# A hybrid decoder layer on eight cores: 64x64 matmuls of both heads grouped, VectorE's dense reads placed behind the recurrence's sums and casts, two value buffers

## The chip, the cores and the metric

One Trainium2 chip, all eight cores, one launch. Every core takes one prompt of 2048 tokens and 16 of the 128 samples of 8 tokens; all weights are the same on each. The time is that of the slowest core in device microseconds.

## The reference

```
xn = RMSNorm(x);  p = xn @ w_in                      # 13,440 columns in one projection
y_conv = B * conv3(C * h) * silu(g_conv)
r,k,v,decay,a from token-shifted columns; kk = k/|k| by head
S = S*decay - (S kk)(kk a)^T + v k^T;  o = S r       # per token, 16 heads of 64x64
y_rwkv = (groupnorm(o) + (sum r k r_k) v) * silu(g_rwkv)
y_mem  = softmax(q K_mem^T / 16) V_mem * silu(g_mem) # 4 heads, 256 memory tokens
h = x + (sum_i sigmoid(m_i) * (y_i @ w_branch_i)) @ w_out;  y = RMSNorm_final(h)
```

The prompt starts from empty states and its memory keys and values come from mem_prompt; the samples have caches of keys, values, conv, shift and matrix states, and all new states are outputs.

## The kernel before, in words

The prompt goes through in four passes (p = 0 to 3) of 512 tokens, the samples (128 tokens) beside passes 0 and 2. Two kinds of work run beside each other on every engine.

**The recurrence** is cut into 72 units: a pair of heads (j, 128 channels) by 256 tokens, or by the 128 tokens of samples. A unit has a *round* of 20 places in the plan's own time (24 for samples). These plan times are only sort keys. In a unit, four chunks of 64 tokens are turned into small matrices. `scan_head` builds them (transposes; products into SBK), then runs six doubling stages (k = 0 to 5) for the two heads h: eight matmuls of 64x64 on head 0 into bank ps4 (PE), a cast of X and Y back to tile XZY (ScalarE, L194), a sum Z into XZY (VectorE, L205), and the same for head 1 in ps5. Stage k stands at `3.4 + 1.25 k`. `scan` then goes through the four chunks in order (`chain_at(c) = 11.8 + 1.8 c`): U = M0 WT + LV X (PE, bank ps3), cast of U (VectorE, L214), the state product M and the output O (PE, ps6 and ps7), the new state M0 or Mtmp (VectorE). `prep` of the next unit projects its r and k (part rk, 16 matmuls of 128x256), then v and its gate (part vg, four quarters of four), mixes them with the previous token (VectorE, L208: r, k, v, gs) and makes w, rn, A, T, B; `post` of the unit before normalises its output.

**The dense work** (conv, memory heads, merge, out, 128x512 matmuls into banks ps0 and ps1 in turn) is laid out by `Plan`: keys such as ("cv", p, j, "C") or ("mm", p, h, "den") take places of two matmuls each from the list `OPEN`, 30 in a round. A bank's next key waits until the key two before is read. ScalarE reads H, q, the gates and the scores; VectorE reads C, G, B, the memory gates, the sum of exponents (`den`, four reciprocals of 128 columns straight from the bank), the products o0 and o1, and the merge products. The conv's two later taps are VectorE's (`conv`, s_dense<-s_dense,s_vecs), its first tap and the last products are GpSimd's.

Each engine's program is a set of generators, one for a piece of work. They yield a plan time before each instruction; `in_order` merges them by that time, so an engine's queue is strictly in the order of these numbers, whoever waits:

```
def in_order(streams):
    heap = []
    for q, it in enumerate(streams):
        z = next(it, None)
        ...
    while heap:
        z, q = heap[0]
        z = next(streams[q], None)
```

Samples' attention (`attend`, rounds 9 to 14): per sample b two loads of 512 KB from GpSimd's queue, keys into two buffers, values into one (`Vc`), then transposes k0 and k1, scores s, and `do` (sum and products), with `do` of b-1 between k1 and s of b. The weights come through a ring of 7 slots, issued on GpSimd's queue in the order of first use, each when the slot's last user is done. By rounds the dense work is: conv and memory heads of pass 0 in 0 to 9, attention 10 to 13, none in 14 to 16, merge of pass 0 in 17 to 23, pass 1 in 24 to 31, its merge 33 to 39, pass 2 in 40 to 46, none in 47 to 55, merge of pass 2 in 56 to 65, pass 3 and its merge to the end.

## Time and profile before

| | |
|---|---|
| median of three runs | 2710.72 us (2710.38 to 2713.29) |
| the profiled execution | 2713.28 us |
| its span, slowest core (7) | 2712.2 us |
| spans of the eight cores | 2703.5 to 2712.2 us |
| TensorE matmul busy | 2205.0 us (81%), 21611 instructions |
| TensorE weight load | 1194.2 us (44%) |
| VectorE | 1432.6 us (53%), 3534 |
| ScalarE | 1256.2 us (46%), 3109 |
| GpSimd | 823.9 us (30%), 1534 |
| mean granted TensorE clock, core 7 | 0.860 |
| chain that ended last | TensorE 57%, VectorE 18%, ScalarE 12%, issue 7%, DMA 3% |

Busy shares are means over stretches with different limits. A granted clock of 1 is 2.4 GHz, of 0.5 is 1.2 GHz; a mean between them is a mixture of the two. In a timeline a row's duration is from its first start to the modelled end of its last matmul, so that the next row's start can lie before it: the starts are what is to be compared.

### The profile page before, as it was taken

The page shows a single profiled execution, that of the slowest core. Times are in us where ns is not written, and L with a number is a line of the kernel's source. Part 1 is how long each engine was busy: PE and PEld are TensorE (multiplying, and loading weights), DVE is VectorE, ACT ScalarE, POOL GpSimd, SP SyncE. Part 2 cuts the span into 40 slices and gives each one's busy share as a digit, 9 for nine tenths or more (in the row PEclk, how much of TensorE's full clock was granted, in tenths as well). Part 3 has the DMA queues.
Part 4 walks back from the last instruction along what each step waited for, and adds up shares of the span by engine and source line. Part 5 has one row for each costly group of instructions (what it writes and reads, how often), then busy time and mean ns, then how long its engine had stood idle before and what let it go on. Part 6 is the DMA issues. An engine that isn't in the chain of part 4 may idle for free.

```text
span 2712.2 us, 56064 instructions; the slowest of 8 cores (2703.5 to 2712.2 us)
## 1 busy us (share of the span) xinstructions
PE 2205.0 (81%) x21611; PEld 1194.2 (44%) x21611; DVE 1432.6 (53%) x3534; ACT 1256.2 (46%) x3109; POOL 823.9 (30%) x1534
## 2 busy tenths in 40 slices
PE   3787788777899988887889788767679999888898
PEld 2454444554444534333445333334444545533344
DVE  2555555434455565555556655565554545556542
ACT  2444444555555545444445443344444545544422
POOL 1322233332233222333343322322222333223232
PEclk8998898666899888998999878886658999878999
DMA  6357323772344363332545533331123333343476
GB/s 140 62 87 141 71 40 61 122 115 33 53 82 80 54 140 55 63 63 49 117 80 103 118 60 63 63 56 23 26 38 65 64 66 68 72 92 58 76 147 127
DMA packets 94829, 209.80 MB, mean 77 GB/s; under 512 B 40521, under 2 KB 42722, under 8 KB 94534
## 3 DMA queue, kind: packets, MB, share of 16 engines
q0 software_dynamic: 49744, 165.96, 37.3%
q1 hardware_dynamic: 44822, 40.26, 5.4%
q8 instruction: 175, 2.87, 0.4%
q14 instruction: 88, 0.72, 0.1%
HBM read 356.30 MB, written 15.82 MB: 137 GB/s over the span
## 4 chain that ended last, share of the span: by engine, by line
PE 57%; DVE 18%; ACT 12%; issue 7%; DMA 3%; POOL 2%; DVEq 0%; ACTq 0%; SPq 0%; POOLq 0%
PE ps L185 53%; PE ps L188 4%; ACT L191 3%; DVE s_dense L208 3%; DMA s_R<-cv 2%; ACT s_mb L191 2%; ACT s_XZY L194 2%; DVE s_dense L217 1%; ACT s_dense L191 1%; DVE s_XZY L205 1%; DVE s_M L201 1%; DVE s_xt L208 1%; DVE s_k L208 1%; ACT s_rn L191 1%; DVE s_s L211 1%
## 5 line engine op out<-in xcount | busy, mean ns | idle before, releaser
L185 PE MATMUL ps<-s_xnT,s_ring 128*128 128x512 bf16 (+1 forms) x4384 | 1009.4, 364 | 89.1 <-DVE s_k L208 56.3
L185 PEld LDWEIGHTS ps<-s_xnT,s_ring 128*128 128x128 bf16 x4384 | 388.7, 104 | 346.4 <-issue 111.5
L194 ACT CAST s_XZY<-ps 128x256 bf16<-128x256 f32 (+2 forms) x816 | 269.0, 334 | 372.0 <-PE ps L185 368.8
L224 POOL DMA_DIRECT2D s_ring<-wall x284 | 163.5, 577 | 749.3 <-PE ps L185 718.5
L205 DVE TENSOR_TENSOR s_XZY<-ps,s_XZY 128x128 bf16<-128x128 f32 (+1 forms) x672 | 189.1, 284 | 207.4 <-ACT s_XZY L194 195.6
L191 ACT ACT_TABLE_LOAD x153 | 196.3, 1283 | 196.3 <-PE ps L185 173.9
L185 PE MATMUL ps<-s_XZY 64*64 64x64 bf16 (+1 forms) x4704 | 228.2, 216 | 62.2 <-DVE s_XZY L205 52.3
L185 PEld LDWEIGHTS ps<-s_XZY 64*64 64x64 bf16 x4704 | 145.0, 113 | 249.6 <-DVE s_XZY L205 124.4
L191 ACT ACTIVATE s_dense<-ps 128x512 f32<-128x512 f32 (+1 forms) x208 | 120.7, 583 | 244.2 <-PE ps L185 242.3
L208 DVE SCALAR_TENSOR_TENSOR s_dense<-s_dense,ps 128x512 f32<-128x512 f32 (+2 forms) x176 | 116.7, 663 | 209.6 <-PE ps L185 117.0
L208 DVE SCALAR_TENSOR_TENSOR s_r<-ps,s_omu,s_mb 128x256 f32<-128x256 f32 x64 | 30.9, 484 | 197.6 <-ACT s_mb L191 167.5
L185 PE MATMUL ps<-s_U,s_tok 64*64 64x64 bf16 (+1 forms) x512 | 60.3, 232 | 76.4 <-DVE s_U L214 76.0
L191 ACT ACTIVATE s_Mst<-s_Mtmp,s_EB 128x64 f32<-128x64 f32 x128 | 44.8, 350 | 158.5 <-DVE s_Mtmp L205 158.4
L214 DVE CAST s_U<-ps 64x128 bf16<-64x128 f32 x272 | 75.8, 281 | 78.4 <-PE ps L185 74.7
L205 POOL TENSOR_TENSOR s_yR<-s_ot,s_gs 128x256 bf16<-128x256 f32 x64 | 46.8, 731 | 231.5 <-DVE s_ot L208 231.4
L191 ACT ACTIVATE s_mb<-ps,s_vecs 128x256 f32<-128x256 f32 x192 | 93.7, 488 | 28.7 <-PE ps L185 28.3
L185 PEld LDWEIGHTS ps<-s_U,s_tok 64*64 64x64 bf16 (+1 forms) x512 | 29.6, 113 | 172.0 <-DVE s_U L214 116.7
L185 PE MATMUL ps<-s_M,s_WT 128*64 128x128 bf16 x256 | 67.6, 264 | 44.5 <-DVE s_M L201 22.8
L205 POOL TENSOR_TENSOR s_w<-s_w,s_k 128x256 f32<-128x256 f32 (+1 forms) x72 | 50.0, 694 | 161.4 <-DVE s_k L208 161.3
L205 DVE TENSOR_TENSOR s_SBK<-ps,s_m 128x512 bf16<-128x512 f32 x128 | 82.4, 684 | 27.3 <-PE ps L185 27.1
L205 DVE TENSOR_TENSOR s_M<-ps,s_Mst 64x64 bf16<-64x64 f32 x256 | 56.4, 220 | 71.7 <-PE ps L185 68.3
L205 POOL TENSOR_TENSOR s_dense<-s_dense 128x512 f32<-128x512 f32 (+2 forms) x72 | 74.6, 1037 | 47.3 <-DVE s_dense L208 46.4
(245 smaller groups left out, 4286.1 us busy)
## 6 DMA issues: line engine op xcount, KB each, us to landing
s_ring<-wall POOLq DMA_DIRECT2D x284, 512.0 KB, 5.7
s_xt<-xall SPq DMA_DIRECT2D x34, 512.0 KB, 9.7
y<-s_xt SPq DMA_DIRECT2D x17, 512.0 KB, 2.7
s_R<-ck POOLq DMA_DIRECT2D x16, 512.0 KB, 6.4
s_R<-cv POOLq DMA_DIRECT2D x16, 512.0 KB, 6.4
s_R<-swkv SPq DMA_DIRECT2D x16, 256.0 KB, 4.9
wkvs<-s_R SPq DMA_DIRECT2D x16, 256.0 KB, 4.7
s_xt<-mem SPq DMA_DIRECT2D x2, 512.0 KB, 14.0
```

The lines of the kernel that those rows point to most:

```text
L185: return self.put(self.e.matmul(out, lhsT, rhs, start=start, stop=stop))
L188: return self.put(self.e.transpose(out, in_, ident))
L191: return self.put(self.e.activation(out=out, in_=in_, func=func, **kw))
L194: return self.put(self.e.copy(out=out, in_=in_))
L201: return self.put(self.e.tensor_scalar(out=out, in0=in0, scalar1=s1, scalar2=None, op0=op0))
L205: return self.put(self.e.tensor_tensor(out=out, in0=in0, in1=in1, op=op))
L208: return self.put(self.e.scalar_tensor_tensor(out=out, in0=in0, scalar=s, in1=in1, op0=op0, op1=op1))
L211: return self.put(self.e.tensor_tensor_scan(out=out, data0=d0, data1=d1, initial=0.0, op0=ALU.mult, op1=ALU.add))
L214: return self.put(self.e.tensor_copy(out=out, in_=in_))
L217: return self.put(self.e.reciprocal(out=out, in_=in_))
L224: return self.e.dma_start(out=out, in_=in_)
```

## The change

**TensorE, stages.** Dense places between the two heads' matmuls are gone: `OPEN` has none, two or one *after* a stage, and the four quarters of vg move from 5.0, 6.2, 7.45, 8.7 to 6.8, 8.05, 9.3, 9.32, so that they too stand between stages. The list has 30 places as before.

**TensorE, chain.** The matmuls of chunk c+1 that don't need the state (LV X, tok tok, SBK tok: six of 64x64) are put as `early(c + 1)` behind chunk c's O, and the state product alternates between ps6 and ps5 (`MB`), for which O's group now starts with SBK tok. The order of conv and memory keys changes in places: "HC", o0, "G", o1, "B" in passes 1 to 3, and o0 o1 behind "GB" in pass 0.

**VectorE.** `behind(z)` moves a dense read that would fall between a stage's end and the second head's sum, or between a state sum and the next cast of U, behind it. The conv's taps and the reciprocals go to the next places of the list `FREE`, which stand right behind a sum, a cast of U or a state sum. The sum of exponents is first copied to K.rd in one instruction, which frees the bank, and then inverted in place. Some dozen plan times in prep and post change by up to 1.3 (rkk 7.6 to 8.55, v 9.9 to 11.02, t8 12.7 to 13.93). ScalarE's and GpSimd's readers follow.

**Samples.** Two value buffers: the second lies over K.rd and K.On, and its first load waits for the last memory product of pass 0. In the eight sample rounds the transposes of the states wait for the end of the previous unit and no longer for its WT, since ps5 is in use longer.

```diff
-OPEN = sorted([1.25, 1.3, 3.15] + [stage_at(k) + 0.95 for k in range(6)] + [3.2, 11.0, 11.15, 11.3, 11.6]
-        + [chain_at(c) + z for c in range(4) for z in (0.25, 0.45, 0.95, 1.3)])
+OPEN = sorted([1.25, 1.3, 3.15, 3.2]
+              + [stage_at(k) + z for k, n in enumerate((2, 2, 1, 1, 0, 1)) for z in (0.95, 0.97)[:n]] + [11.0, 11.1, 11.2]
+              + [chain_at(c) + z for c in range(4) for z in (0.25, 0.45, 0.95, 1.3)])
+FREE = sorted([2.35, 3.5, 4.75] + [stage_at(k) + 1.37 for k in range(1, 6)] + [chain_at(c) + z for c in range(4) for z in (0.32, 0.96)])
...
+def behind(z):
+
+    s = round_of(z)
+    for lo, hi in [(stage_at(k) + 0.9, stage_at(k) + 1.36) for k in range(1, 6)] + [(chain_at(c) + 1.35, chain_at(c + 1) + 0.31) for c in range(3)]:
+        if lo <= z - s < hi:
+            return s + hi
+    return z
...
-                yield ((0.9, 1.0, 1.1, 1.2), (5.0, 6.2, 7.45, 8.7))[part][q]
+                yield ((0.9, 1.0, 1.1, 1.2), (6.8, 8.05, 9.3, 9.32))[part][q]
...
+        def early(c):
...
+            for h in range(2):
+                mm(S0[HS(x), G * 128 + 64 * h:G * 128 + 64 * h + 64], K.XZY[HS(x), 2 * h + G, 64:128], K.LV[HS(x), 2 * h + G, :], h == 0, False)
...
+            for h in range(2):
+                mm(MB[c % 2][HS(h), cc], K.tok[rows, G, 2, HS(h)], K.tok[rows, G, 3, HS(h)], True, False)
...
+            for h in range(2):
+                mm(O[HS(h), cc], K.tok[HS(x), G, 3, HS(h)], K.SBK[HS(x), h, G, 192:256], True, False)
...
+            if c < 3:
+                early(c + 1)
...
-        E.wait_ge(S["act_sc"], (g - 1, "wt", 1))
+        E.wait_ge(S["dve_sc"], (g - 1, "end"))
...
-            yield PLAN.end(key) + 0.75
+            yield taps_at(p, j)[0]
...
+            cp(K.rd[:, :], o[:, :]).then_inc(up((p, h, "sum")), 1)
+            read(key, "dve_mm", (p, h, "sum"))
...
+                ins = E.rcp(K.rd[:, 128 * q:128 * q + 128], K.rd[:, 128 * q:128 * q + 128])
...
-        yield 7.6
+        yield 8.55
...
-            yield PLAN.end(("sa", b - 1, "do")) + 0.2
-            E.wait_ge(S["pe_sa"], (b - 1, "do"))
-        E.dma(K.Vc, K.cv[b].rearrange("(m p) c -> p m c", m=2)).then_inc(S["vb"].up(b, 16), 16)
+            yield PLAN.end(("sa", b - 2, "do")) + 0.2
+            E.wait_ge(S["pe_sa"], (b - 2, "do"))
+        E.dma(K.Vc[b % 2], K.cv[b].rearrange("(m p) c -> p m c", m=2)).then_inc(S[f"vb{b % 2}"].up(b, 16), 16)
```

How instructions move is best seen in the engines' lists. TensorE, merge of pass 0 (the unit of rows 4 to 7), stages 4 and 5; ps4 and ps5 are the heads' banks, ps2 takes vg, ps0 and ps1 dense work. Before:

```order
L185 MATMUL ps4<-s_XZY 64x64 x8
L185 MATMUL ps2<-s_xnT1,s_ring4 128x256 x4
L185 MATMUL ps5<-s_XZY 64x64 x8
L185 MATMUL ps1<-s_xnT0,s_ring0 128x512 x2
L185 MATMUL ps4<-s_XZY 64x64 x4
L185 MATMUL ps5<-s_XZY 64x64 x4
L185 MATMUL ps1<-s_xnT0,s_ring0 128x512 x2
L185 MATMUL ps0<-s_yM,s_ring0 128x512 x6
```

and now:

```order
L185 MATMUL ps4<-s_XZY 64x64 x8
L185 MATMUL ps5<-s_XZY 64x64 x8
L185 MATMUL ps2<-s_xnT1,s_ring3 128x256 x8
L185 MATMUL ps4<-s_XZY 64x64 x4
L185 MATMUL ps5<-s_XZY 64x64 x4
L185 MATMUL ps0<-s_yM,s_ring0 128x512 x8
```

The vg quarter and the dense pair that stood between the heads now stand behind both; two quarters of vg stand behind stage 4.

TensorE, the same unit, from U's matmuls of chunk 0 to those of chunk 1 (ps3 is U, ps6 the state product, ps7 the output). Before:

```order
L185 MATMUL ps6<-s_U,s_tok 64x64 x2
L185 MATMUL ps7<-s_SBK,s_U 64x64 x2
L185 MATMUL ps1<-s_xnT0,s_ring5 128x512 x4
L185 MATMUL ps3<-s_LV,s_XZY 64x64 x2
L185 MATMUL ps3<-s_M00,s_WT 64x128
L185 MATMUL ps7<-s_AR1,s_M00 128x64
L185 MATMUL ps7<-s_SBK,s_tok 64x64 x2
L185 MATMUL ps6<-s_tok 64x64 x2
L185 MATMUL ps0<-s_yR0,s_ring5 128x512 x4
L185 MATMUL ps6<-s_U,s_tok 64x64 x2
```

and now:

```order
L185 MATMUL ps6<-s_U,s_tok 64x64 x2
L185 MATMUL ps7<-s_SBK,s_U 64x64 x2
L185 MATMUL ps3<-s_LV,s_XZY 64x64 x2
L185 MATMUL ps5<-s_tok 64x64 x2
L185 MATMUL ps7<-s_SBK,s_tok 64x64 x2
L185 MATMUL ps1<-s_xnT0,s_ring5 128x512 x4
L185 MATMUL ps3<-s_M00,s_WT 64x128
L185 MATMUL ps7<-s_AR1,s_M00 128x64
L185 MATMUL ps0<-s_yR0,s_ring5 128x512 x4
L185 MATMUL ps5<-s_U,s_tok 64x64 x2
```

Three pairs for chunk 1 (LV, tok, SBK) moved up behind chunk 0's output; M0 AR now has the tile shape of the dense block that follows it.

VectorE, pass 1, memory head 2, the last two chunks of a unit's chain around the reciprocals (ps3 is U, ps6 and ps5 the state product). Before:

```order
L214 CAST s_U<-ps3 64x128
L208 SCALAR_TENSOR_TENSOR s_dense<-ps0,s_dense 128x512
L208 SCALAR_TENSOR_TENSOR s_ot<-s_ot,s_hv,s_m2 128x256
L205 TENSOR_TENSOR s_M00<-ps6,s_Mst 64x64 x2
L217 RECIPROCAL s_dense<-ps1 128x128 x2
L208 SCALAR_TENSOR_TENSOR s_ot<-s_ot,s_hv,s_v1 128x256
L217 RECIPROCAL s_dense<-ps1 128x128 x2
L214 CAST s_U<-ps3 64x128
L211 SCALAR_TENSOR_TENSOR s_s<-s_maskP,s_w 128x256
```

and now:

```order
L214 COPY s_dense<-ps1 128x512
L205 TENSOR_TENSOR s_M00<-ps6,s_Mst 64x64 x2
L208 SCALAR_TENSOR_TENSOR s_ot<-s_ot,s_hv,s_m2 128x256
L217 RECIPROCAL s_dense<-s_dense 128x128
L214 CAST s_U<-ps3 64x128
L217 RECIPROCAL s_dense<-s_dense 128x128
L208 SCALAR_TENSOR_TENSOR s_ot<-s_ot,s_hv,s_v1 128x256
L205 TENSOR_TENSOR s_Mtmp<-ps5,s_Mst 128x64
L211 SCALAR_TENSOR_TENSOR s_s<-s_maskP,s_w 128x256
L217 RECIPROCAL s_dense<-s_dense 128x128
L214 COPY s_ot<-ps7 128x256
```

The four reciprocals stood in two pairs of two on the bank, ahead of the last cast of U; now one copy frees the bank and the reciprocals stand singly behind the state sum and the casts.

## Rows read from the trace of the kernel before

**Rows 1.** The spans and granted clocks of the cores, the profiled one.

```profile
core 7: 2712.2 us, clock 0.860
```

**Rows 2.** Windows: microseconds, busy time by engine (instructions), PE clock, DMA share, GB/s.

```profile
470.40:621.80 151.40, 115.42 (x1638) 82.53 (x1638) 63.60 (x194) 87.48 (x190) 50.37 (x99) 0.66 0.70 113
707.30:893.10 185.80, 172.78 (x1692) 86.02 (x1692) 100.93 (x268) 98.63 (x239) 65.19 (x120) 0.99 0.48 80
965.60:1237.20 271.60, 220.25 (x1990) 106.81 (x1990) 158.80 (x366) 128.38 (x314) 83.26 (x161) 0.89 0.39 70
1788.80:2025.60 236.80, 165.14 (x1936) 104.81 (x1934) 128.99 (x353) 114.45 (x316) 62.36 (x128) 0.63 0.18 30
```

**Rows 3.** TensorE's waits over the span: total us, times, longest us.

```profile
PE ps L185 <- DVE s_U L214: 76.0, 69, 3.8
PE ps L185 <- DVE s_XZY L205: 69.5, 92, 2.8
PE ps L185 <- DVE s_k L208: 57.5, 59, 3.7
...
PE ps L185 <- DMA s_R<-cv: 17.7, 8, 4.5
```

**Rows 4.** Timeline of TensorE: start us, us to the end, engine, operation, count.

```profile
837.09 0.31 PE L185 MATMUL ps<-s_i64b,s_SBK 64*64 64x64 bf16 x8
837.23 0.29 PE L185 MATMUL ps<-s_tok,s_SBK 64*64 64x64 bf16 x8
837.46 1.04 PE L185 MATMUL ps<-s_yC,s_ring 128*128 128x512 bf16 x4
```

**Rows 5.** Timeline of TensorE, a chunk of the state chain in that round.

```profile
855.44 0.22 PE L185 MATMUL ps<-s_U,s_tok 128*64 128x64 bf16 x2
855.59 0.22 PE L185 MATMUL ps<-s_SBK,s_U 64*64 64x64 bf16 x2
855.74 1.04 PE L185 MATMUL ps<-s_yR,s_ring 128*128 128x512 bf16 x4
856.71 0.24 PE L185 MATMUL ps<-s_LV,s_XZY 64*64 64x64 bf16 x2
```

**Rows 6.** Timeline of all engines, a doubling stage in the same round.

```profile
845.22 0.36 PE L185 MATMUL ps<-s_XZY 64*64 64x128 bf16 x8
...
845.51 0.60 PE L185 MATMUL ps<-s_xnT,s_ring 128*128 128x512 bf16 x2
845.63 0.37 ACT L194 CAST s_XZY<-ps 128x256 bf16<-128x256 f32 x1 [0.46 <-PE ps L185]
846.03 0.29 DVE L205 TENSOR_TENSOR s_XZY<-ps,s_XZY 128x128 bf16<-128x128 f32 x1 [0.55 <-ACT s_XZY L194]
...
846.05 0.32 PE L185 MATMUL ps<-s_XZY 64*64 64x64 bf16 x8
```

**Rows 7.** Timeline of TensorE, the first quarter of vg in that round.

```profile
840.66 0.60 PE L185 MATMUL ps<-s_xnT,s_ring 128*128 128x256 bf16 x4 [0.52 <-DVE s_k L208]
```

**Rows 8.** Timeline of all engines, first chunk of a conv round's chain.

```profile
1108.33 2.67 DVE L208 SCALAR_TENSOR_TENSOR s_dense<-s_dense,s_vecs 128x512 f32<-128x512 f32 x2 [0.39 <-POOL s_dense L202]
1108.40 1.26 POOL L205 TENSOR_TENSOR s_yM<-s_dense 128x512 bf16<-128x512 f32 x1
...
1108.91 0.24 PE L185 MATMUL ps<-s_M,s_WT 128*64 128x128 bf16 x1
...
1111.24 0.22 PE L185 MATMUL ps<-s_U,s_tok 64*64 64x64 bf16 x2 [0.58 <-DVE s_U L214]
```

**Rows 9.** The groups by line: busy us, mean ns, idle before and releaser.

```profile
L191 ACT ACTIVATE s_dense<-ps 128x512 f32<-128x512 f32 (+1 forms) x208 | 120.7, 583 | 244.2 <-PE ps L185 242.3
```

**Rows 10.** Instructions of tile s_dense on VectorE: count, min/median/max ns, first and last start.

```profile
L208 DVE SCALAR_TENSOR_TENSOR s_dense<-s_dense,s_vecs x64: 651/752/1891, 69.3 to 2595.5; 128x512 f32<-128x512 f32 x64
L217 DVE RECIPROCAL s_dense<-ps x64: 890/943/959, 251.7 to 2588.3; 128x128 f32<-128x128 f32 x64
...
L214 DVE COPY s_dense<-ps x9: 270/692/693, 166.2 to 2602.6; 128x512 f32<-128x512 f32 x8, 25x128 f32<-25x128 f32 x1
```

More of the change, by code:

```diff
@@ L537, with taps_at, den_at @@
 T_FIN = max(T_END, PLAN.end(("cv", NP - 1, 7, "B")) - 14.0)
+def taps_at(p, j):
+    if p == "S":
+        z = PLAN.end(("cv", p, j, "A"))
+        return z + 0.75, z + 0.95
+    z = next_free(behind(PLAN.end(("cv", p, j, "C")) + 0.15) + 0.5)
+    return z, next_free(z + 0.1)
+def den_at(p, h):
+    z = [behind(PLAN.end(("mm", p, h, "den")) + 0.15)]
+    for q in range(4):
+        z.append(next_free(z[-1] + 0.1))
+    return z
 def in_order(streams):
@@ L949, in scan @@
             yield chain_at(c)
-            for h in range(2):
-                mm(S0[HS(x), G * 128 + 64 * h:G * 128 + 64 * h + 64], K.XZY[HS(x), 2 * h + G, 64:128], K.LV[HS(x), 2 * h + G, :], h == 0, False)
             E.wait_ge(S["act_sc"], (g, "wt", x))
@@ L1503, in norm @@
         ts(K.xnb[q % 2][:], K.xt[q % NX][:], rs, ALU.mult).then_inc(S["dve_nrm"].up(("xn", key)), 1)
-        yield PLAN.end(key) + 0.15
+        yield behind(PLAN.end(key) + 0.15)
         E.wait_ge(S["pe_nrm"], key)
@@ L1521, in lora @@
         omu = K.omu[:, 24:25]
-        yield PLAN.end(key) + 0.2
+        yield behind(PLAN.end(key) + 0.2)
         E.wait_ge(S["act_lora"], ("m", p))
@@ L1533, in mem_nat @@
         q = key[1]
-        yield PLAN.end(key) + 0.2
+        yield behind(PLAN.end(key) + 0.2)
         E.wait_ge(S["pe_kv"], ("nat", q))
@@ L1550, in conv @@
             return
-        yield PLAN.end(key) + 0.15
+        z = behind(PLAN.end(key) + 0.15)
+        yield max(z, taps_at(p, j)[1] + 0.02) if x == "B" else z
         if p == "S":
@@ L1572, in conv @@
             if x == "G":
-                yield PLAN.end(key) + 0.2
+                yield behind(PLAN.end(key) + 0.2)
             E.wait_ge(S["act_cv"], ("g", c))
@@ L1624, in mem_sample @@
         h = key[1]
-        yield PLAN.end(key) + 0.2
+        yield behind(PLAN.end(key) + 0.2)
         E.wait_ge(S["act_mm"], ("S", h, "g"))
@@ L1635, in attend @@
         o = bank(key)
-        yield PLAN.end(key) + 0.15
+        yield behind(PLAN.end(key) + 0.15)
         E.wait_ge(S["pe_sa"], (b, x))
@@ L1651, in merge @@
             return
-        yield PLAN.end(key) + 0.15
+        yield behind(PLAN.end(key) + 0.15)
         m = K.mgi[p, ct, i]
@@ L1667, in merge_sample @@
             return
-        yield PLAN.end(key) + 0.15
+        yield behind(PLAN.end(key) + 0.15)
         m = K.mgi["S", ct, 0]
@@ L1683, in out @@
         z = PLAN.end(key)
-        yield z + 0.15
+        yield behind(z + 0.15)
         E.wait_ge(S["pe_out"], (p, li, hf))
@@ L2029, in mem @@
             return
-        yield PLAN.end(key) + 0.6
+        yield max(behind(PLAN.end(key) + 0.15), den_at(p, h)[4]) + 0.45
         dv = int(x[1])
@@ L2041, in attend @@
             return
-        yield PLAN.end(key) + 0.5
+        yield behind(PLAN.end(key) + 0.15) + 0.35
         E.wait_ge(S["dve_sa"], (b, "o"))
@@ L2069, in merge @@
             return
-        yield PLAN.end(key) + 0.6
+        yield behind(PLAN.end(key) + 0.15) + 0.45
         E.wait_ge(S["dve_mg"], (p, ct, i))
@@ L2083, in merge_sample @@
             return
-        yield PLAN.end(key) + 0.6
+        yield behind(PLAN.end(key) + 0.15) + 0.45
         E.wait_ge(S["dve_mg"], ("S", ct, 0))
@@ L2230, in kv_store @@
     def kv_store(q):
-        yield PLAN.end(("nat", q)) + 0.6
+        yield behind(PLAN.end(("nat", q)) + 0.2) + 0.4
         E.wait_ge(S["dve_kv"], q)
```

120 lines of the change are left out of this document (66 added, 54 removed).

## The prediction

> **What bounds the kernel now.** I read the page first, then the windows of four kinds of rounds, then what TensorE waited for, then the timeline of single places. The profiled execution took 2713.28 us, its span 2712.2 us [rows 1]; the median of the runs is 2710.72, 2.6 less. The windows [rows 2] show TensorE first everywhere. Six merge rounds (707 to 893) take 31.0 us each, with TensorE busy 93% at a granted clock of 0.99, nearly all at 2.4 GHz. Seven rounds with conv and attention heads of pass 1 (966 to 1237) take 38.8 us each, busy 81%, clock 0.89. Four rounds of sample attention take 37.9 us at 0.66, nine rounds without dense filler 26.3 us at 0.63. All but the last matmuls pass through TensorE in one order, so time falls in two ways: less TensorE time per round, or shorter waits of TensorE. The list of its waits [rows 3] says for what: VectorE's cast of U 76.0 us, the sums into XZY 69.5, the mix of k 57.5, the sample values 17.7.
>
> **Changes of tile shape.** Where dense matmuls (128\*128) and recurrence matmuls (64\*64) alternate, starts are further apart than the work. In the timeline [rows 4] eight 64\*64 matmuls take 0.14 us when eight of the same shape follow (837.09 to 837.23), and 0.23 when a dense one follows (837.46): leaving costs 0.09. Entering: four 128x512 and an entry took 0.97 (855.74 to 856.71) [rows 5], two and an entry 0.54 (845.51 to 846.05) [rows 6]; the two differ by 0.43 for two matmuls, which leaves 0.11 for the entry. So 0.10 us a change. Counted through both programs' lists for TensorE, neighbours of unlike tile shape number 3973 before and 2905 after; an ordinary round goes from 63 to 44. 1068 x 0.10 = 107 us. In merge rounds all of it counts, in the others a part turns into waiting for the same releaser; I take 85%, **-91 us**. Upper bound 0.15 a change, if nothing of the gap of two matmuls between two changes (855.44 to 855.59) [rows 5] were their own: -160. Lower bound: half of the 107 comes back as waits, -53.
> The Trainium skill (TensorEngine Tiling (Array Packing), Key Properties) says that a change of tiling mode drains TensorE, and TensorE: Matmul & The Clock Gate (Single matmul latency) puts the fixed part of one matmul's latency at 166 ns. A drain of that size is a skill-based estimate of 177 us for 1068 changes; the rows, at 0.10, have it smaller, and the sum goes by the rows.
>
> **The vg projection later.** Its first quarter waits for VectorE's k, 0.52 us in the round shown (840.66) [rows 7], 57.5 us in all, 59 times [rows 3]. It moves from place 5.0 to 6.8 of the round, one and a half stages on, about 2.5 us of real time at 1.66 a stage; the mean wait is 1.0. I take four fifths as gone, **-46** (bounds -57.5 and 0). What is late next: v, gs and the sums of squares follow within fewer stages, and rn, kkn, A, B stand where they stood before the next round; I give that no price but keep it in the range.
>
> **Two value buffers.** The load of sample b no longer waits for b-1's last read. TensorE waited 17.7 us in 8 places for it [rows 3]; the K loads still share the engines. **-12** (bounds -17.7 and 0: the wait can pass to ck). The number of loads is the same, 32 on GpSimd's queue; the second value load now stands behind head 3's last product there, and rounds of other work lie between that and its use.
>
> **VectorE's order.** The place in [rows 8] shows the fault: two conv taps of 2.67 us together (one held up beside GpSimd's product, 1.26 us) start at 1108.33; the state matmul whose result VectorE must cast starts at 1108.91, the cast comes only after the taps, and U's own matmul at 1111.24, after 0.58 us of waiting. The change puts taps and reciprocals behind U's cast or behind the state sum, and dense reads behind the second head's sum. U's waits are 76.0 us; some are the plain latency of sum, matmul and cast, so I take half: **-38** (bounds -76 and +20, a quarter more, if a tap now meets the state sum instead).
> The sums are harder. In [rows 6] a head's matmuls start at 845.22, ScalarE casts 845.63 to 846.00, VectorE's sum ends 846.32: 1.10 us. Heads follow each other at 0.83, so a stage lasts 1.66 and each head has 0.5 us to spare. Grouped, the stage is two changes shorter, 1.46, and the second head's matmuls start 0.19 behind the first's. Its cast waits for the first head's (end 0.78), ends 1.15, its sum ends about 1.47; it is due at 1.46 + 0.19 = 1.65. Spare: 0.3 for the first, 0.18 for the second. Where ScalarE first has a dense read of 0.58 [rows 9] the second head is late by 0.4. Over 64 rounds there are some four such reads a round (208 in that row, the copies beside them), and 11 of a round's 30 dense places lie between the stages: 1.5 a round, 64 x 1.5 x 0.4 = 38 us lost. Against it the dense reads and rkk no longer stand ahead of the sums, a third of the 69.5: 23 us won. Together **+15** (bounds -35, half of the waits gone, and +150).
>
> **Clock.** Waits fall by 46 + 12 + 38 - 15 = 81 us. The core's mean granted clock was 0.860 [rows 1], that is 28% of the time at 1.2 GHz. The waiting rounds have 0.89 or less, the merge rounds 0.99 [rows 2]. If 28% becomes 25%, 81 us pass to 2.4 GHz and at most half is won, less where no stream runs: **-20** (bounds -40 and 0).
>
> **Added.** Sixteen copies of a bank (0.69 us each, 11 us of VectorE) ahead of the reciprocals, which free the bank after 0.69 instead of four times 0.94 [rows 10]; VectorE is 42 to 46% idle in the rounds of [rows 2] with dense work. Cost **+3**, from 0 to 11. If that cover goes, the o0 bank is read late, and TensorE's third product waits. In eight sample rounds the state transposes now wait for the unit before to end: 8 x 1.1, the mean wait for U, **+9**, from 0 to 30 (8 x 3.8, the longest). Weights: the vg slots are held differently, but no wait of TensorE for the ring stands in its list; 0.
>
> Sum: -91 -46 -12 -38 +15 -20 +12 = -180. 2713.3 - 180 = 2533, and 2.6 less for the median: **2531 us**.
>
> **Rivals.**
> (B) The second head gives back more: each of 320 grouped stages waits 0.35 us, since other casts and reads of ScalarE also stand there. +112 instead of +15: 2628 us. For it: spare falls from 0.5 to 0.18. Against: at 93% busy the merge rounds show hardly any wait today.
> (C) VectorE's order was the whole fault: U's waits go entirely (-38 more), the sums' too (-69 instead of +15): 2531 - 38 - 84 = 2409, some latency stays: 2425.
> (D) Slower. The same queue of casts decides. Without the sums' term the change wins 195 us, 0.61 a stage over 320 stages; from a mean wait of 0.61 us it loses. Where the sums are waited for today it is 0.76 each (69.5/92) [rows 3]. In every stage that is 243 us: 2711 - 195 + 243 = 2759. For it: that wait is usual where ScalarE is late. Against: it needs ScalarE late in every stage, and it is busy under half of a conv round (128 of 272 us [rows 2]).
> (E) It doesn't do what it says: changes vanish from the list but TensorE stands at the same releasers as before, at their own pace: 2711. Against: merge rounds, busy 93%, have no such pace.
> (F) Taps collide where they now stand. A tap took 0.65 at least and 1.89 at most [rows 10]; the 1.24 between them comes when GpSimd's product is under way [rows 8]. For 64 taps and 64 reciprocals directly ahead of the state sum, two thirds uncovered: 85 x 1.24 = 106, 2637 us. In SBUF — State Buffer (Who interferes with whom) the Trainium skill says that an instruction of VectorE with two SBUF inputs and one of GpSimd that reads SBUF exclude each other for their whole length. By that rule, which the 1.89 agrees with, moving a tap never shortens it, only chooses who waits.
>
> **How the numbers follow.** A 0.58, B 0.19, C 0.08, D 0.06, E 0.03, F 0.06. A, B, C and F are faster: 0.91. D is slower, with a third of E: 0.07. Same: 0.02, where 0.2% (5 us) is about what can be told from no change. A's own range is 2460 to 2600 (changes at half to 0.15, U's waits from nothing to all, in part together). The range takes in most of B and F above and a little of C below: **2445 to 2660**; outside are 0.06 of C, D and E, and the ends of B: 0.19.
>
> **What would show it.** The profile after: ordinary merge rounds near 29 us, conv rounds near 35. In TensorE's list of waits, k under 15 us, cv under 6, U under 45; XZY from 70 to 100. In the timeline both heads' matmuls together, 1.46 a stage. Mean granted clock 0.87 or more. Wrong would be: XZY waits over 200 us (D), U waits above 76 with taps of 1.9 us (F), or merge rounds still at 31 us (E).

## The result: 2415.8 us, below the range, and the profile after

| | before | after |
|---|---|---|
| median of four runs | 2711.55 us | 2415.78 us |
| ratio, 95% interval | | 0.8906 (0.8889 to 0.8924) |
| profiled span, slowest core | 2712.2 us | 2412.7 us (core 5) |
| mean granted clock of that core | 0.860 | 0.892 |

The change wins 296 us where 180 was forecast; the time lies 29 us below the range's lower end and nearest to rival C (2425). The chip has a slower state that some runs of either kernel fall into; one of the four runs of the changed kernel did (2522.25 us), and such runs are left out of every ratio here and below.

The windows of the changed kernel, of the same four kinds of rounds as [rows 2], with the columns of that group:

```profile
436.00:557.20 121.20, 102.50 (x1645) 77.99 (x1642) 64.60 (x194) 85.97 (x189) 49.93 (x99) 0.73 0.96 145
627.70:798.30 170.60, 162.12 (x1694) 83.51 (x1693) 102.22 (x269) 96.28 (x239) 65.84 (x121) 0.97 0.51 87
862.90:1101.30 238.40, 196.59 (x1992) 98.69 (x1991) 161.35 (x369) 126.76 (x315) 84.54 (x160) 0.94 0.46 85
1582.30:1795.90 213.60, 161.43 (x1936) 104.61 (x1935) 131.67 (x355) 114.11 (x315) 65.02 (x129) 0.66 0.20 33
```

Six merge rounds fell from 31.0 to 28.4 us each, seven conv rounds from 38.8 to 34.1, four attention rounds from 37.9 to 30.3, and the nine rounds without dense work from 26.3 to 23.7. The first two are near the forecast (29 and 35). The last is the surprise: a round without dense work has hardly a change of shape less (263 before and 239 after in nine), no dense read and no tap, and is yet 2.6 us shorter.

TensorE's waits in the changed kernel (total us, times, longest us), to be held against [rows 3]:

```profile
PE ps L185 <- DVE s_XZY L205: 46.7, 80, 2.8
PE ps L185 <- DVE s_M L201: 45.2, 39, 2.8
...
PE ps L185 <- DVE s_U L214: 30.4, 49, 3.4
...
PE ps L188 <- DVE s_M L201: 13.3, 15, 2.1
...
PE ps L185 <- DVE s_k L208: 0.8, 1, 0.8
```

and, of the kernel before, the two lines on the cast of the state (s_M) that [rows 3] does not have:

```profile
PE ps L188 <- DVE s_M L201: 25.6, 26, 2.7
...
PE ps L185 <- DVE s_M L201: 22.8, 28, 1.7
```

U fell from 76.0 to 30.4, k from 57.5 to 0.8, the sample values are gone; all three as forecast. The sums into XZY fell too, from 69.5 to 46.7, where a rise was forecast. Part of U's fall only moved to the other wait of the state chain: the wait for M rose from 22.8 to 45.2 on L185 and fell from 25.6 to 13.3 on L188, so that U and M together went from 124 to 89, by 36 us and not by 46.

A grouped stage lasts about what was worked out, 1.46 us, in the one place looked at: in a merge round (the round of [rows 4], TensorE's starts) two heads' sixteen matmuls, vg's dense ones and the next stage's sixteen stand 1.45 apart.

```profile
754.93 0.54 PE L185 MATMUL ps<-s_XZY 64*64 64x128 bf16 x16
...
755.40 1.04 PE L185 MATMUL ps<-s_xnT,s_ring 128*128 128x256 bf16 x6
...
756.38 0.44 PE L185 MATMUL ps<-s_XZY 64*64 64x64 bf16 x16
```

The list that the prediction does not use is VectorE's own. Before, what VectorE itself waited for:

```profile
DVE s_s L211 <- POOL s_w L202: 49.8, 40, 1.7
...
DVE s_v L208 <- ACT s_rn L191: 42.6, 33, 4.5
...
DVE s_v L208 <- ACT s_gs L191: 18.9, 15, 3.6
...
DVE s_rn L208 <- ACT s_rn L191: 11.5, 16, 1.9
```

and after:

```profile
DVE s_s L211 <- POOL s_w L202: 14.0, 19, 1.7
...
DVE s_v L208 <- ACT s_gs L191: 9.6, 12, 2.4
...
DVE s_v L208 <- ACT s_rn L191: 8.4, 14, 2.3
DVE s_rn L208 <- ACT s_rn L191: 6.8, 12, 0.9
```

123 us became 39. None of these operations is urgent: the scan of the next unit's decays (s_s), v and its factor t8 (s_v), kkn (s_rn). But the queue is strict, and what stands behind them is. The end of a round without dense work, VectorE before:

```profile
1887.54 0.29 DVE L214 CAST s_U<-ps 64x128 bf16<-64x128 f32 x1 [0.18 <-PE ps L185]
1889.32 0.42 DVE L211 TENSOR_TENSOR_SCAN s_s<-s_maskS,s_w 128x128 f32<-128x128 bf16 x1 [1.48 <-POOL s_w L202]
1889.77 0.22 DVE L205 TENSOR_TENSOR s_Mtmp<-ps,s_Mst 128x64 f32<-128x64 f32 x1
1890.03 0.51 DVE L201 TENSOR_SCALAR s_M<-s_Mtmp,s_EB 64x64 bf16<-64x64 f32 x2
```

and after:

```profile
1673.07 0.29 DVE L214 CAST s_U<-ps 64x128 bf16<-64x128 f32 x1
1673.40 0.35 DVE L208 SCALAR_TENSOR_TENSOR s_ot<-s_ot,s_hv,s_v 128x128 f32<-128x128 f32 x1
1673.78 0.22 DVE L205 TENSOR_TENSOR s_Mtmp<-ps,s_Mst 128x64 f32<-128x64 f32 x1
1674.04 0.51 DVE L201 TENSOR_SCALAR s_M<-s_Mtmp,s_EB 64x64 bf16<-64x64 f32 x2
1675.05 0.60 DVE L211 TENSOR_TENSOR_SCAN s_s<-s_maskS,s_w 128x128 f32<-128x128 bf16 x1 [0.49 <-POOL s_w L202]
```

Before, the state sum (s_Mtmp) starts 2.23 us after the cast of U, because the scan stands ahead of it and waits for GpSimd; now it starts 0.71 after, and the scan waits behind it, where no state sum stands behind the scan. The Trainium skill (PSUM — Partial Sum Buffer, Engine vs sequencer instructions) calls the queues of ScalarE, VectorE and GpSimd strict FIFO; the timeline agrees, in which nothing on VectorE starts in the 1.48 us that it sits idle before the scan.

**Where the 296 us are.** Every gap between the starts of two consecutive matmuls was split in three: the first one's columns at the granted clock (stream); at a change of shape up to 0.13 us of the rest (0.20 at half clock) as the change's; what is left, from 0.05 us on, as a wait. Us from the first unit's preparation to the last matmul, "half" the time at 1.2 GHz in it, "full" the streams if all ran at 2.4 GHz:

```
           time   half  changes  their us  waits  streams   full
before   2679.1  754.3     3973     430.5  533.5   1620.1 1390.9
after    2379.2  515.4     2905     319.0  418.6   1550.7 1387.1
u_dve    2630.9  791.9     2905     330.0  583.9   1627.1 1382.6
u_pe     2494.8  583.7     3973     422.8  390.8   1576.0 1393.6
u_stage  2464.3  590.5     3429     371.9  427.8   1570.9 1386.2
v_prep   2498.9  672.5     2905     325.4  497.8   1584.9 1385.2
v_taps   2478.6  628.0     2905     322.1  473.5   1591.7 1385.3
v_behind 2411.0  522.2     2905     319.0  446.1   1555.4 1387.3
w_scan   2436.3  573.4     2905     319.2  457.2   1567.2 1386.5
b_prep   2617.1  733.9     3973     429.6  466.5   1623.1 1391.5
g_early  2409.6  549.5     2933     325.3  431.7   1561.2 1386.9
c_fill   2391.4  498.3     2951     322.6  416.0   1563.0 1400.2
```

Changes 111 us, waits 115, streams 69. The three don't add up to the time: some 90 us in each kernel are gaps below 0.05. Each row is one core of one profiled run, the slowest, but core 1 in u_pe (its slowest core, 6, took 2534) and core 7 in v_prep, so small differences are loose. The price of a change does not hang on the limit of 0.13: in the trace of before, the gap beyond the columns at a change has a median of 0.098 us at 2.4 GHz (3046 of them) and 0.137 at 1.2 GHz (928).

### The profile page after: what moved, and what is told of

It reads as the page before. It is cut to its first block, busy times and chain, and to the rows that moved or that the text cites. A ratio compares the mean times of both kernels' runs of the same rounds, so it can differ in the third digit from the quotient of the medians.

```text
span 2412.7 us, 56027 instructions; the slowest of 8 cores (2401.6 to 2412.7 us)
## 1 busy us (share of the span) xinstructions
PE 2026.0 (84%) x21611; PEld 1144.5 (47%) x21611; DVE 1446.6 (60%) x3550; ACT 1238.6 (51%) x3109; POOL 826.9 (34%) x1534
## 4 chain that ended last, share of the span: by engine, by line
PE 61%; DVE 17%; ACT 12%; issue 7%; POOL 1%; DMA 1%; DVEq 0%; ACTq 0%; SPq 0%; POOLq 0%
PE ps L185 57%; PE ps L188 4%; ACT L191 3%; DVE s_dense L208 2%; ACT s_dense L191 2%; DVE s_M L201 2%; ACT s_XZY L194 1%; DVE s_xt L208 1%; DVE s_XZY L205 1%; DVE s_R L205 1%; DVE s_dense L217 1%; ACT s_xnb L191 1%; DVE s_SBK L205 1%; ACT s_rn L191 1%; DVE s_dense L205 1%
## 5 line engine op out<-in xcount | busy, mean ns | idle before, releaser
L185 PE MATMUL ps<-s_xnT,s_ring 128*128 128x512 bf16 (+1 forms) x4384 | 942.8, 354 | 50.2 <-DVE s_dense L208 26.1
L185 PEld LDWEIGHTS ps<-s_xnT,s_ring 128*128 128x128 bf16 x4384 | 400.1, 103 | 298.8 <-issue 74.2
L194 ACT CAST s_XZY<-ps 128x256 bf16<-128x256 f32 (+2 forms) x816 | 258.2, 337 | 241.3 <-PE ps L185 237.7
L205 DVE TENSOR_TENSOR s_XZY<-ps,s_XZY 128x128 bf16<-128x128 f32 (+1 forms) x672 | 175.7, 284 | 125.7 <-ACT s_XZY L194 92.8
L185 PE MATMUL ps<-s_XZY 64*64 64x64 bf16 (+1 forms) x4704 | 185.8, 211 | 54.2 <-DVE s_XZY L205 40.1
L185 PEld LDWEIGHTS ps<-s_XZY 64*64 64x64 bf16 x4704 | 131.4, 111 | 176.5 <-DVE s_XZY L205 127.7
L185 PE MATMUL ps<-s_M,s_WT 128*64 128x128 bf16 x256 | 66.2, 259 | 75.6 <-DVE s_M L201 45.2
L202 POOL TENSOR_SCALAR s_w<-s_w 128x256 f32<-128x256 f32 (+1 forms) x72 | 29.9, 416 | 290.9 <-ACT s_w L191 290.8
L185 PEld LDWEIGHTS ps<-s_M,s_WT 128*64 128x64 bf16 x256 | 28.3, 111 | 151.1 <-DVE s_M L201 62.0
L185 PEld LDWEIGHTS ps<-s_U,s_tok 64*64 64x64 bf16 (+1 forms) x512 | 28.9, 109 | 118.8 <-issue 63.1
L185 PE MATMUL ps<-s_U,s_tok 64*64 64x64 bf16 (+1 forms) x512 | 58.6, 226 | 30.7 <-DVE s_U L214 30.4
```

Source lines behind the costliest of these rows:

```text
L185: return self.put(self.e.matmul(out, lhsT, rhs, start=start, stop=stop))
L194: return self.put(self.e.copy(out=out, in_=in_))
L202: return self.put(self.e.tensor_scalar(out=out, in0=in0, scalar1=s1, scalar2=s2, op0=op0, op1=op1))
L205: return self.put(self.e.tensor_tensor(out=out, in0=in0, in1=in1, op=op))
```

## The experiments

Each kernel is compared with the kernel before on its chip; "us" below is the ratio times 2711.5, and the sign and number behind it the distance to the change (0.8906, 2415 us), or to before where the kernel starts from it.

### The four parts, undone one at a time

**u_dve**: all of VectorE's order back.

```diff
 def behind(z):
+    return z
...
-    z = next_free(behind(PLAN.end(("cv", p, j, "C")) + 0.15) + 0.5)
-    return z, next_free(z + 0.1)
+    z = PLAN.end(("cv", p, j, "C"))
+    return z + 0.75, z + 0.95
...
-        z.append(next_free(z[-1] + 0.1))
+        z.append(z[0] + 0.05 + 0.2 * q)
...
-        yield -1.85
+        yield -2.2
...
-        yield 8.55
+        yield 7.6
...
```

(and so on for the fifteen times of prep and post.)

> The changed kernel with VectorE's order as before: dense reads where they fell, taps at their old places, the reciprocals right behind their copy, old plan times in prep and post; TensorE's list stays the new one (2905 changes of tile shape). Split of the gain of 296 us by rounds in the two traces: 111 from changes of shape, 115 from waits, 69 from matmuls that no longer run at half clock. Theory (each part gives what its own row says): the changes stay won, U's waits come back from 30 to some 65 us, k's stay gone; 2450 to 2500 us. Rival (VectorE's order was the larger part, as the prediction's C has it): more than half of the gain goes, 2560 us or more. Second rival (grouped stages bring the second head's cast and sum close, so that the old order now collides with it): waits for XZY over 100 us.

Ratio 0.9799 (0.9758 to 0.984): 2657 us, +242. The theory of "each part its own row" fell at once, and what both rivals forecast came. TensorE's list is the new one, 2905 changes, their us stay won (330), but its waits are 584, more than before the change:

```profile
PE ps L185 <- DVE s_XZY L205: 115.9, 125, 4.1
PE ps L185 <- DVE s_U L214: 110.4, 99, 4.6
```

**u_pe**: TensorE's part back, that is `OPEN`, vg's places and the ungrouped chain with one bank for the state product.

```diff
-OPEN = sorted([1.25, 1.3, 3.15, 3.2]
...
+OPEN = sorted([1.25, 1.3, 3.15] + [stage_at(k) + 0.95 for k in range(6)] + [3.2, 11.0, 11.15, 11.3, 11.6]
...
-                yield ((0.9, 1.0, 1.1, 1.2), (6.8, 8.05, 9.3, 9.32))[part][q]
+                yield ((0.9, 1.0, 1.1, 1.2), (5.0, 6.2, 7.45, 8.7))[part][q]
...
-        S0, MB, O = ps[3], (ps[6], ps[5]), ps[7]
+        S0, S3, O = ps[3], ps[6], ps[7]
```

> The changed kernel with TensorE's list as before (dense places between the heads, vg at its old places, the chain's matmuls in old order and one bank for the state product): again 3973 changes of shape, VectorE's new order and both value buffers kept. Theory: 1068 changes at 0.104 are 111 us, k's waits 40 to 57 us, and part of the half-clock time comes back (20 to 50): 2590 to 2640 us. Rival (VectorE's order the larger part): 2520 us or less.

Ratio 0.9382 (0.9316 to 0.9447): 2544 us, +129, between theory and rival. Its waits for the sums and for U are far below those of the changed kernel (46.7 and 30.4):

```profile
PE ps L185 <- DVE s_XZY L205: 23.2, 58, 1.4
...
PE ps L185 <- DVE s_U L214: 13.3, 12, 2.8
```

With both buffers kept, the old and new of the two engines' lists make a square: 2711 before, 2657 with TensorE's new list alone (-54), 2544 with VectorE's alone (-167), 2415 with both (-296). The buffers' 20 us (u_buf) stand in both single steps, so the two parts together give 95 us more than apart. TensorE's part (grouping and vg's place) is worth some 34 us under the old order of VectorE and 129 under the new. The intervals of the two runs are 11 and 18 us to either side. The square is not quite pure: both single steps keep the new order of conv and memory keys, and u_dve keeps the copy of the sum of exponents.

The waits have a square too, and it says what TensorE's part does to them. The sums into XZY: 69.5 before, 115.9 with TensorE's new list alone, 23.2 with VectorE's alone, 46.7 with both. U: 76.0, 110.4, 13.3, 30.4. So under either order of VectorE TensorE's part made both waits longer (the sums by 46 and by 24 us, U by 34 and by 17), and VectorE's order cut them (the sums by 46 and 69, U by 63 and 80). Under the new order TensorE's part took 104 us of changes and nearly 60 of k's wait, and yet all waits of the split rose, 390.8 to 418.6: some 85 us of other waits came in their place.

**u_stage**: of this only `OPEN` and vg's places (the chain stays grouped).

> The changed kernel with only the stages of TensorE's list as before (dense places and vg between the two heads; 3429 changes, 524 more than 2905); the chain stays grouped. Theory: 524 at 0.104 are 55 us, k's waits 40 to 57 us, half clock 10 to 30: 2520 to 2560 us. Rival (VectorE's order alone carries it): 2470 or less.

Ratio 0.9182 (0.9156 to 0.9208): 2490 us, +75, so the chain's grouping is the other 54 of u_pe's 129. That is below the theory's 2520 and above the rival's 2470. Changes cost 53 us more for 524, 0.10 each. k's wait is back at 63.1, but XZY's fell from 46.7 to 21.9.

**u_buf**: one value buffer (`Vc` and its semaphore single, the load of b behind `do` of b-1).

> The changed kernel with one value buffer for the samples. Theory: the waits for the value load come back (17.7 us in eight places before) and some half-clock time in rounds 10 to 13, whose clock rose from 0.66: 2428 to 2445 us. Rival (buffers did nothing, the four rounds became shorter by grouping alone): 2416 to 2420 us.

Ratio 0.898 (0.8961 to 0.8999): 2435 us, +20, and the wait is back:

```profile
PE ps L185 <- DMA s_R<-cv: 23.3, 8, 6.4
```

### VectorE's order, by its parts

**v_prep**: `behind` and `FREE` stay, only the fifteen plan times of prep and post back (u_dve's edit from -1.85 on). **v_behind**: only `behind` returns z. **v_taps**: only `taps_at` and the reciprocals' places back.

> The changed kernel with only the plan times of prep and post on VectorE and GpSimd back (rkk 7.6, v 9.9, gs 10.5, t8 12.7, kkn 13.55 and the others); dense reads, taps and reciprocals stay in their new places. VectorE's order as a whole was worth 241 us on the new list of TensorE (2657 against 2416). In the thirteen rounds without dense work, where only these times can act, it was worth 43.6 us, 3.4 a round. Theory P (these times are most of it): 3.4 in each of 72 rounds, 2600 us or more. Theory Q (the dense reads and taps are most of it, as the prediction argued): the 44 us of the rounds without dense work and little else, 2455 to 2490 us.

> The changed kernel with dense reads of VectorE where they fell (no moving behind a sum or a state sum); taps and reciprocals stay in their new places, and prep and post at their new times. Theory Q: the merge rounds lose what they lost when all was undone (50 us in 24 rounds) and the conv rounds as much a round (60 in 30): 2500 to 2530 us. Theory P: under 30 us, 2445 or less.

> The changed kernel with only the conv's taps and the reciprocals at their old places (0.75 and 0.95 behind C, and right behind the copy). They stand in conv rounds alone, which lost 138 us when all of VectorE's order was undone. Theory Q: half to all of this, 2480 to 2550 us. Theory P: 2.9 us a round is the rest, 138 less 30 times 3.4 is 36 us: 2430 to 2460 us.

0.9343 (0.9328 to 0.9358), 0.9023 (0.9003 to 0.9042) and 0.9273 (0.9258 to 0.9288): v_prep, v_behind and v_taps are +118, +32 and +100 us. They add up to 250, against 242 for all at once. Neither theory holds as a whole: v_prep (2533 us) lies between P's 2600 and Q's 2490, v_behind (2447) is 2 us from P's, v_taps (2514) is in Q's range. The order's gain has no single carrier. `behind` acts on the sums: their wait is 72.5 us in v_behind, 46.7 in the change. v_prep loses 51 of its us in the thirteen rounds without dense work (306 to 357), 34 in merge rounds; v_taps loses 90, nearly all, in the conv rounds (1052 to 1142).

**w_tap**: the taps alone back, without the reciprocals.

> The changed kernel with the conv's two taps at 0.75 and 0.95 behind C, the reciprocals in their new places. Both together cost 99 us (2514 against 2416). There are 64 taps of 0.65 to 1.9 us and 64 reciprocals of 0.94. Theory (the taps, with their waits for GpSimd's first tap, stand ahead of a cast or a sum): 60 to 90 of the 99, 2475 to 2505 us. Rival (four reciprocals of 0.94 us in a row, 3.8 us, are the block): under 30, 2445 or less.

0.9133 (0.9091 to 0.9175): +62, at the low end of the theory; what is left of v_taps for the reciprocals is 38, not measured by itself and loose by the two intervals.

### The plan times, one by one

**w_scan**: one number.

```diff
-        yield -1.85
+        yield -2.2
```

> The changed kernel with one plan time of VectorE back: the scan of the next unit's decays at -2.2 and not -1.85, that is ahead of the third chunk's last state sum and not behind it. It waits for GpSimd's w: VectorE sat idle 50.7 us before it (45 times) with all prep times back, 54.1 us with all of VectorE's order back, and 14.0 us in the changed kernel. Theory (what stands behind a waiting instruction in VectorE's queue is what prices it): some 37 us of idle time come back, each with the state sum, and so the next round, behind it, and some half-clock time: 2440 to 2475 us. Rival (GpSimd's w is a wait beside the path, v and t8 carry the prep times' 117 us): 2425 or less.

0.9109 (0.9088 to 0.913): +55 us for one number, inside the theory's range, but not by its reckoning. The transposes of the next round wait for the state, 36.3 us where it was 13.3, and VectorE's idle time before the scan rose only from 14.0 to 24.9, by 11 us and not by 37:

```profile
PE ps L188 <- DVE s_M L201: 36.3, 26, 3.4
...
DVE s_s L211 <- POOL s_w L202: 24.9, 25, 1.7
```

The rest is likely the scan's own length: it now stands ahead of the state sum in every round, 0.69 us at the median of the 64 long ones. An operation out of place costs what it waits and what it lasts.

**w_t8**: t8 and kkn back.

```diff
-        yield 13.93
+        yield 12.7
...
-        yield 13.92
+        yield 13.55
```

> The changed kernel with t8 at 12.7 and kkn at 13.55 again (behind the first chunk's state sum and ahead of the second chunk's cast; they wait for ScalarE's rn behind two table loads). VectorE's idle time before v<-rn was 49.6 us in 40 places with all times back, 8.4 in the changed kernel. Theory (idle time of VectorE with a cast behind it): 20 to 45 us, 2436 to 2461. Rival (v and gs carry the rest): 2425 or less.

0.8998 (0.8973 to 0.9023): +25 us, in the theory's range. VectorE waits for rn with the cast of U behind it, and TensorE for U:

```profile
DVE s_v L208 <- ACT s_rn L191: 46.0, 37, 3.1
```

```profile
PE ps L185 <- DVE s_U L214: 73.0, 74, 3.8
```

U's wait rose by 42.6 us; M's fell from 45.2 to 18.7, so that most of the 42.6 was not new.

**w_v**: rkk 8.55 to 7.6, v 11.02 to 9.9, gs 11.04 to 10.5, GpSimd's carry 11.4 to 10.3.

> The changed kernel with rkk 7.6, v 9.9, gs 10.5 on VectorE and GpSimd's carry 10.3 again. On this list the last quarter of vg stands at 9.32, so v at 9.9 waits for ScalarE's gate (76.4 us idle in 66 places with all times back, 9.6 in the changed kernel) with the last stage's sums behind it. Theory: most of the remaining 63 us, 2450 to 2480. Rival (t8 carries it): 2435 or less.

0.906 (0.904 to 0.908): +42 us, in the theory's range. VectorE waits for the gate with the last stage's sums behind it, and TensorE for XZY:

```profile
DVE s_v L208 <- ACT s_gs L191: 79.4, 66, 4.6
```

```profile
PE ps L185 <- DVE s_XZY L205: 71.2, 93, 4.7
```

55, 25 and 42 make 122, and v_prep is 118: within the intervals (4 to 7 us to either side of each) seven of the fifteen times account for it, each an operation in front of an urgent one. The other eight (A, T, B and post's) were not tried alone. Part of w_v is new: v at 9.9 stands right behind vg's new last place (9.32), so the later vg needs the later v; before, this wait was 18.9 us.

### The same numbers in the kernel before

**b_scan**: -2.2 to -1.85 in the kernel before. **b_prep**: all fifteen times of prep and post in the kernel before, nothing else.

> The kernel before, with one plan time of VectorE changed: the scan of the decays at -1.85 and not -2.2, behind the last state sum. VectorE's idle time before this scan was 49.8 us in 40 places. Theory: 36 to 40 us of it leave the state's path, with some half-clock time: 2660 to 2685 us. Rival (in the old order something else is late then, such as t8 behind ScalarE's rn, or E and the transposes behind a later scan): 2700 or more.

> The kernel before with all fifteen prep and post times of the changed one (VectorE and GpSimd), nothing else. VectorE's idle time before s_s, v and rn is 123 us there (49.8, 42.6, 18.9, 11.5); in the changed kernel it is 39. Theory (the same idle time leaves the path on either list): 50 to 90 us, 2620 to 2660 us, U's waits under 60. Rival (on the old list the times only pay for themselves through the scan's 24 us): 2680 or more.

b_scan 0.9913 (0.9888 to 0.9937): 2688 us, -24, just above the theory's band. b_prep 0.9752 (0.9724 to 0.9779): 2644 us, -67, as expected: U's waits fell from 76.0 to 43.4, TensorE's waits in the split by 67, and the shapes changed as often as before. So the times are a gain on either list, but on the new one the same times are worth 118. Part of that is vg's new place (w_v above); that shorter stages and chunks make the same operation late by more is likely, and not shown by itself. In b_scan VectorE's idle time before the scan fell from 49.8 to 12.0 us, 38 us, and the scan's own length left the place too; 24 us of it all reached the time.

### vg's later place

**u_vg**: vg at 5.0, 6.2, 7.45, 8.7 again, `OPEN` new. **g_early**: vg grouped at 5.5, 6.8, 8.05, 9.3.

> The changed kernel with vg's four quarters at 5.0, 6.2, 7.45 and 8.7 again, between the two heads of stages 1 to 4: 3265 changes of shape, 360 more. Theory A (changes 37 us, k's wait mostly replaced by others when it goes, 10 us net, half clock 10 to 20): 2465 to 2485 us. Rival (k's wait is a gain of its own, 46 us as predicted, beside the changes): 2495 or more.

> The changed kernel with vg grouped at 5.5, 6.8, 8.05 and 9.3, the first quarter a stage earlier: 2933 changes, 28 more. The wait for k comes back in part or whole (0.8 us in the changed kernel, 57.5 before). Theory A (that wait takes the place of the waits for XZY's sums that follow it, 46.7 us now against 21.9 with the old stages): 2415 to 2435 us. Rival (it is added to them): 2450 or more.

The ratios are u_vg 0.9248 (0.911 to 0.9385), +93, and g_early 0.8964 (0.8865 to 0.9062), +16. Their intervals are wide, as two of the four runs of the kernel before that they stand on took 2745 and 2752 us. The other two took 2713.9 and 2717.1; against these, three of the four runs of u_vg (2524 to 2528 us; the fourth, of which the lines below are, took 2552) are +107 and those of g_early (2445 to 2453) +31. So u_vg is in the rival's range either way. In u_vg k's wait is back whole:

```profile
PE ps L185 <- DVE s_k L208: 55.5, 59, 5.7
PE ps L185 <- DVE s_XZY L205: 52.1, 104, 2.5
```

and in g_early in part:

```profile
PE ps L185 <- DVE s_XZY L205: 38.5, 66, 2.8
PE ps L185 <- DVE s_k L208: 33.3, 51, 2.7
```

Of the 33.3 us, 8 had stood in XZY's wait. That is nearer to the rival (the wait adds) than to theory A. Of u_vg's time 37 us are its 360 changes (at 0.104), and most of the rest is the wait for k with the half-clock time that goes with it; the prediction's 46 us hold about, given the new places of the dense work.

That condition matters. u_stage has vg and the dense places both back and took 2489 to 2499 us; u_vg has vg alone back, 164 changes fewer, and took 2524 or more, with XZY's wait at 52.1 us where u_stage has 21.9. So with vg at its old places, moving the dense work from between the heads to behind them lost some 30 us by these runs, though the two ratios' intervals overlap. As far as they go, grouping the dense places paid only together with vg's move.

### The clock

**c_fill**: more matmuls in rounds without dense work.

```diff
                 ins.then_inc(S["pe_sc"].up((g, "x", k, h)), 1)
+                if h == 1 and k >= 1 and (14 <= g <= 16 or g == 32 or 47 <= g <= 55):
+                    E.wait_ge(S["act_sc"], (g, "lv"))
+                    for q in range(4):
+                        mm(ps[6][:, 256 + 128 * (q % 2):384 + 128 * (q % 2)], K.twob[:], K.identb[:])
```

> The changed kernel, and in the thirteen rounds without dense work four more matmuls of 128x128 on constants, into a part of ps6 that nobody reads, behind the second head of stages 1 to 5 (224 in all, counted once more as 46 changes of shape). In these rounds 191 of 306 us ran at half clock, and the matmuls' streams took 146 us where 96 would do at full clock. Theory (the granted clock follows how much TensorE does, so it is a gain of its own beside the waits): half-clock time there falls by a third or more, the streams by 15 us or more, against 0.2 to 0.4 us of delay a place (10 to 20 us): the whole within 10 us of 2416, the clock of these rounds above 0.75. Rival (the clock there doesn't follow from what TensorE does in them): the clock stays at 0.65 to 0.7 and the time rises by 15 to 40 us.

There is one run to compare and so no interval; it took 2426.5 us, and its split shows the thirteen rounds at 317.0 us (305.9 in the change) with 184.6 at half clock (190.9), streams 160.7 (146.1) of which 12.5 are the new work. Half-clock time fell by 6 us where the theory asked for a third of 191, and the mean granted clock of these rounds is 0.71 for 0.69: on the clock the rival is nearly right. The time, some 10 us up, lies between the two. The filler also waits for ScalarE's cast of LV (9.5 us of TensorE's waits, none before), which is part of its cost. What in a stretch sets the clock stays open. What can be said is by bookkeeping: the streams' excess over full clock was 229 us before, 164 after, 245 in u_dve, 200 in v_prep, 206 in v_taps, 182 in u_pe. It goes with waits and changes together (964, 738, 914, 823, 796, 814 us), by 0.25 to 0.75 for each us of them, counted from the change. Which of the two moves the other isn't shown, and b_prep, where the excess stayed at 232 while waits fell by 67, shows that it isn't a law.

### Two versions beyond the change

**n_post**: d 16.35 to 18.2, e 17.52 to 18.25, GpSimd's y 17.9 to 18.5. **n_t8**: t8 13.93 to 14.57.

> A new version of the changed kernel: post's d and e (0.48 us each at 256 columns, 0.35 at 128) leave the state chain, in which VectorE has hardly a gap, for the place behind the last state sum: d 18.2 for 16.35, e 18.25 for 17.52, GpSimd's y 18.5 for 17.9. Theory (whatever stands between a state product and its cast costs TensorE's wait for U or M): 0.2 to 0.4 us a round, 15 to 30 us less, 2386 to 2402 us. Rival (the next round's copy of O and the first masks come later by as much): 2410 to 2430 us.

> A new version of the changed kernel: t8 at 14.57 for 13.93, behind the second chunk's state sum and not between its cast and its sum (0.42 us). Theory (M waits 45 us in 39 places, longest where t8 and kkn stand ahead of the sum): 5 to 20 us less, 2396 to 2411. Rival (t8 then stands ahead of the third cast, which is as tight): 2412 to 2425.

n_post: 0.8923 (0.8903 to 0.8944), 2419 us, no gain, as the rival had it: neither U's wait (30.4 to 30.8) nor M's (45.2 to 44.5) moved. n_t8: 0.8858 (0.883 to 0.8886), 2402 us, 13 less than the change, in the theory's range, its interval just below that of the change. TensorE's two waits for M show it, 45.2 to 20.7 on L185 and 13.3 to 14.4 on L188:

```profile
PE ps L185 <- DVE s_M L201: 20.7, 25, 2.3
PE ps L188 <- DVE s_M L201: 14.4, 18, 2.1
```

while U's rose from 30.4 to 42.3: in part the wait only moved.

## Why the prediction was too high

- **Changes of shape**: -91 forecast, -111 measured in the split. The price was right (0.104 against 0.10), and u_stage gives 0.10 a change once more. The 85% was to allow for changes that turn into waits, and under VectorE's new order they did so by more: from u_pe to the change 104 us of changes and nearly 60 of k's wait went, and some 85 of other waits came. It doesn't show in the total, as VectorE's order took more waits away than that. By the drain of the Trainium skill (TensorEngine Tiling (Array Packing), Key Properties), priced with the 166 ns of TensorE: Matmul & The Clock Gate (Single matmul latency), the estimate was 177 us; the measured 111 is below it.
- **vg later**: -46; k's wait fell by 56.7, and u_vg and g_early show most of such a wait as net, with the dense work at its new places. The prediction also takes rn, kkn, A and B as standing where they stood; the diff moves kkn from 13.55 to 13.92, A from 14.2 to 14.55 and B from 15.6 to 15.74.
- **Value buffers**: -12 forecast, 20 by u_buf; the upper bound was 17.7, the wait in before's trace. With one buffer in the changed kernel the wait is 23.3, which covers the 20.
- **U**: -38; the waits fell by 45.6, inside the bounds, and with M's beside them by 36. The size is right by luck: VectorE's order alone took 63 us off U's wait (76.0 to 13.3 in u_pe), and TensorE's part, for which the term has nothing, gave 17 back. Nor was it the taps alone: the taps and reciprocals back make U's wait 49.4, t8 and kkn back make it 73.0.
- **Sums into XZY**: +15 forecast, -23 measured. The half that made the term positive, the lateness of the second head, was real: forecast 38, measured 24 under VectorE's new order and 46 under the old (TensorE's part as a whole, vg's place in it). Wrong was the other half, "a third of the 69.5": VectorE's order took 46 us of the 69.5 away on the old list of TensorE and 69 of 115.9 on the new. The risk of B and D was real, and VectorE's order is what covered it.
- **Clock**: -20, bounds -40 and 0; the streams lost 69 us. Mis-sized: it was reckoned on 81 us of fewer waits, and 226 us of waits and changes went.
- **The step that failed** is the one on VectorE's order. With its two terms, 38 us for U and 23 for the sums, it was forecast at 61 us beside the clock. It measured 147 us on TensorE's old list (u_pe, the buffers' 20 taken off) and 242 on the new (u_dve). The prediction priced taps and dense reads by one timeline [rows 8] and gave the "dozen plan times in prep and post" of the diff no term at all; they were worth 67 us in the kernel before and 118 in the changed one, the taps and reciprocals 100, `behind` 32. The rows that told it (VectorE's waits for s_w, s_rn and s_gs, 123 us) stood in the trace of before: TensorE's largest waits name VectorE as the last releaser, so the list had to be followed one engine further. And the terms were added as if independent; they are not: 54 and 167 us apart (20 of it in both) make 296 together. Why the two parts help each other by 95 us is shown in the waits of u_dve (584 in all), not derived.
- Of the rivals, C was right in kind (VectorE's order the larger part), and its number, 2425, is near by luck: it had U's and the sums' waits at nothing, where 30.4 and 46.7 us are left, and no term for the plan times. Of F's sign one half came, a tap took up to 2.56 us (before up to 1.89), and the other, U's waits above 76, did not:

```profile
L208 DVE SCALAR_TENSOR_TENSOR s_dense<-s_dense,s_vecs x64: 720/752/2560, 64.3 to 2292.5; 128x512 f32<-128x512 f32 x64
```

The median is 752 in both. Their new places won 62 us all the same (w_tap).

## What to carry to other kernels

In a kernel whose engines are strict queues, list the waits of the *releasing* engine too, and for each of its waiting instructions ask what stands behind it in the queue: an operation without hurry that waits ahead of a state sum delays the whole chain by its wait and its own length (here 2.23 us against 0.71 from cast to sum, and 55 us in all for one plan time). Moving it by one place can win that, and can also only move the wait, as n_post and part of n_t8 show. Plan times in a diff are moves and each needs a term. Regrouping the bound engine made its waits for the others longer in this kernel, so their order has to be set with it; the two together gave 95 us more than apart.
